# Setting aside the outputs of three expert pairs in DRAM and adding them per token by indirect DMA

## The chip, the cores and the metric

One program on one NeuronCore of a Trainium2 chip. The metric is the device time in microseconds of one execution. TensorE is called PE below, VectorE DVE, ScalarE ACT, GpSimd POOL, SyncE SP; a small q behind a name is that engine's instruction queue.

## The reference, cut to what matters

The program computes a two-layer block (`first_block`) and after it a second two-layer block whose layers end in a mixture of experts. Only the first expert stage (layer 0 of `second_block`, called `moe0`) is touched. It takes 512 tokens of width 1024 (256 of the sequence `xl`, 256 of the context `xc`), and gives each the two best of 32 experts:

```python
def hier_moe(xf, w_rg, b_rg, w_re, b_re, w1, w3, w2):
    ...
    gate = jax.nn.softmax(top_v, axis=-1) * g_val
    expert = g_idx * EXPERTS_PER_GROUP + top_i
    ...
    def expert_block(args):
        xblk, e = args
        return (jax.nn.silu(xblk @ w1[e]) * (xblk @ w3[e])) @ w2[e]
    ...
    out = jnp.zeros((T + 1, D), yb.dtype).at[row_tok].add(yb * row_gate[:, None].astype(yb.dtype))
```

`w1[e]` and `w3[e]` are 1024 x 512, `w2[e]` is 512 x 1024, all float32, so each is 2048 KB. In the layer the result is added to the residual with a gate row each for the two halves of the tokens:

```python
            f = hier_moe(jnp.concatenate([hl2, hc2], axis=0), *moe_args)
            xl = xl + g2_l * f[:B * L].reshape(B, L, D)
            xc = xc + g2_c * f[B * L:].reshape(B, Lc, D)
```

## The kernel before, in words

Every engine runs one instruction list, written by hand; semaphores order them. Class `Experts` holds the expert stages: `Experts(0, 4, ...)` is `moe0` (`nt` = 4 tiles of 128 tokens), `Experts(1, 2, ...)` is `moe1`. In `moe0` the 32 experts are worked through in 16 pairs (`self.groups` = 16, `self.lanes` = 2): the 128 partitions of a pair are 64 slots for tokens of the one expert and 64 for the other (`cap` = 64). A pair needs six weight tiles of 2048 KB, two each of w1, w3 and w2; SP loads all 96 in the order of their use into nine places in SBUF (`load_weights`, L2604), each as soon as PE has done with the tile that lay there nine tiles earlier (`done_with`). The second halves of the last two tiles come from `load_last_parts` (L2620).

For pair c PE does, in this order (`pe`, `pe_hidden`, `pe_turn`, `pe_out`, `pe_combine`):

1. the two hidden products w1 and w3 (L2693, 32 matmuls each, `hid1.c` and `hid3.c`); each waits for its two weight tiles
2. the transposes of the next pair's input rows (L2666, `turn`)
3. `pe_combine` of the pair before, six products of eight (L2758)
4. the transposes of the gated hidden values (L2706, `hidt`), and the other two products of `pe_combine`
5. the product with w2 (L2721, `out`), into two PSUM banks

`pe_combine` spreads the 128 output rows of a pair over the tokens: for each of four token tiles and two halves of the width, one 128 x 128 matrix of zeros and ones (`PICK`, slots by tokens) times the gated output rows `YW`, into one PSUM bank. DVE adds each of the eight results to the residual `X` (L3128, `add`). Beside it DVE makes for each pair the product of the hidden values (L3136, `prod`), a copy of half of the turned rows (L2995), `PICK` (L3148, `pick`), and `YW`: the output times the slot's gate and the gate row `GB` of the sequence (`yx`) and of the context (`yc`), four instructions (L3121).

POOL's queue fetches the input rows of a pair by indirect DMA from `expert_inputs` (L3216), two pairs ahead; the list holds one token number for each slot, and a number out of bounds for an empty one, which is left out. ACT does the silu and two copies for each pair. A block for tokens beyond the 64 slots (`n_over`) stands behind the pairs.

After `moe0` come the attention (`at`) and `moe1`, whose weights are loaded by the same SP list.

Of the kernel before, what the change touches and what calls it, by code (L numbers as in the profile page):

```python
# [15 lines left out]
F32 = mybir.dt.float32  # L16
I32 = mybir.dt.int32
U32 = mybir.dt.uint32
ALU = mybir.AluOpType
ACT = mybir.ActivationFunctionType  # L20
AXX = mybir.AxisListType.X

P = 128
D = 1024
# [10 lines left out]
RING = 5  # L35
PAIRS = NE // 2
NO_TOKEN = 16384

# [144 lines left out]
def build_program(nc, a, out, table, PARAM_AT, stop=None):  # L185

    ctx = ExitStack()
    with ctx:
        def sb(name, cols, dt=F32):
            return ctx.enter_context(nc.sbuf_tensor(name, [P, cols], dt))  # L190
# [4 lines left out]
        X = sb("resid", 4 * D)[:, :].rearrange("p (t d) -> p t d", t=4)  # L195
# [23 lines left out]
        def cst(name, rows=P):  # L219
            o, n = CONST_AT[name]  # L220
            return CST[0:rows, o:o + n]
# [3 lines left out]
        def upto(who, key):  # L225
            return table.get((who, key), 1)
# [135 lines left out]

        mod_dram = nc.dram_tensor("mod_rows", (2, 2, 6 * D), F32, kind="Internal").ap()
        xm_dram = nc.dram_tensor("expert_inputs", (4 * P, D), F32, kind="Internal").ap()
        OVF, EIDX = sb("overflow_blocks", 20, I32), sb("expert_index", 32, U32)
        GWK = sb("choice_gates", 8)
        LIST = sb("token_of_slot", PAIRS, I32)
# [2102 lines left out]
        class Experts:  # L2470
            def __init__(self, layer, nt, following):
# [21 lines left out]
                self.slots_turned, self.slots_of = s("over_slots_turned"), s("over_slots_copied")  # L2493
                self.block, self.made, self.added = s("over_outputs_copied"), s("over_sums_ready"), s("over_sums_added")
                self.o_loaded, self.o_rows = s("over_loaded"), s("over_inputs_loaded")
                self.w = [a[f"w{j}_2"][layer] for j in (1, 3, 2)]
                self.rb = RB[:, 0:2 * nt].rearrange("p (t k) -> p t k", t=nt)

# [155 lines left out]
            def pe_turn(self, te, c):  # L2654
                pe, p, L, b = te.eng, te.p, self.L, c % 2
                pe.wait_ge(self.rows_in[b], 16 * (c // 2) + 16 * b)
                if c >= 1:
                    pe.wait_ge(sems["act"], upto("act", f"{L}.xt0.{c - 1}"))
                    pe.wait_ge(sems["dve"], upto("dve", f"{L}.xt1.{c - 1}"))
                if c >= 3:  # L2660
                    pe.wait_ge(sems["dve"], upto("dve", f"{L}.add{2 * self.nt - 1}.{c - 3}"))
                if c >= 2 and self.nt == 2:
                    pe.wait_ge(sems["dve"], upto("dve", f"{L}.add1.{c - 2}"))
                for hf in range(2):
                    for j in range(4):
                        m = pe.transpose(PS[:, hf, P * j:P * j + P], XG[:, b, 512 * hf + P * j:512 * hf + P * j + P], ident)  # L2666
                    p.step(m, f"{L}.turn{hf}.{c}")
# [30 lines left out]
            def pe_out(self, te, c):  # L2698
# [6 lines left out]
                for j in range(4):  # L2705
                    m = pe.transpose(PS[:, 4, P * j:P * j + P], HP[:, j::4], ident)  # L2706
                p.step(m, f"{L}.hidt.{c}")
                if c >= 1 and not ending:
                    self.pe_combine(te, c - 1, (2 * self.nt - 2, 2 * self.nt - 1))
                if ending:  # L2710
                    pe.matmul(PS[:, 6, 0:384], ident, CST[:, 0:384], start=True, stop=True)
# [59 lines left out]
            def pe(self, te):  # L2771
# [75 lines left out]
                for c in range(self.groups):  # L2847
                    self.pe_hidden(te, c, 0)
                    if c >= 1 and self.nt == 2:
                        self.pe_combine(te, c - 1, range(2 if c < self.groups - 1 else 4))  # L2850
                    if (c, self.nt) == (self.groups - 1, 2):
                        for _ in range(8):
                            pe.matmul(PS[:, 6, :], ident, CST[:, 0:512], start=True, stop=True)
                    self.pe_hidden(te, c, 1)
                    late = self.nt == 2 and c == 0
                    if c + 1 < self.groups and not late:
                        self.pe_turn(te, c + 1)
                    if c == 0:
                        self.pe_slot_gates(te)
                    elif self.nt == 4:  # L2860
                        self.pe_combine(te, c - 1, range(2 * self.nt - 2))
                    if c == 1:
                        pe.wait_ge(sems["dve"], upto("dve", L + ".over"))
                        n = pe.value_load(OVF[0:1, 16:17], min_val=0, max_val=15)
                    self.pe_out(te, c)
                    if late:
                        self.pe_turn(te, 1)
# [129 lines left out]
            def dve(self, dv, p):  # L2997
# [116 lines left out]
                do(dv.tensor_scalar(self.EO[:, 0:16], self.EO[:, 0:16], float(NE - 1), None, ALU.min))  # L3114
                do(dv.tensor_copy(OVF[0:1, 0:17], self.EO[:, 0:17]), L + ".over")

                def weighted(c, n, kind):
                    if kind == 0:
                        dv.wait_ge(sems["pe"], upto("pe", f"{L}.out{n}.{c}"))
                    cols = slice(512 * n, 512 * n + 512)  # L3120
                    p.step(dv.scalar_tensor_tensor(out=self.YW[kind][:, cols], in0=PS[:, 6 + n, :], scalar=SLOT_GATE[:, c:c + 1],  # L3121
                                                   in1=GB[:, kind, cols], op0=ALU.mult, op1=ALU.mult), f"{L}.{('yx', 'yc')[kind]}{n}.{c}")

                def add(c, i, *keys):
                    t, n = self.units[i]
# [4 lines left out]
                for c in range(self.groups):  # L3130
# [9 lines left out]
                    if c == 0:  # L3140
                        dv.wait_ge(sems["pe"], upto("pe", f"{L}.gates"))
                        p.step(dv.tensor_copy(SLOT_GATE[:, 0:self.groups], PS[:, 5, 0:self.groups]))
                        p.settle()
                        dv.wait_ge(gate_loaded[1 + 2 * l], 32 - 16 * l)
                    else:
                        for i in range(early, 2 * nt):
                            add(c - 1, i)
                    p.step(dv.tensor_tensor(self.PICK[:, 0:nt, :], cst("iota").unsqueeze(1).to_broadcast([P, nt, P]),  # L3148
                                            TOKEN_IN[:, c, 0:nt].unsqueeze(2).to_broadcast([P, nt, P]), ALU.is_equal), f"{L}.pick.{c}")
                    if c == 1:  # L3150
                        n_over = dv.value_load(OVF[0:1, 16:17], min_val=0, max_val=15)
                    for n in range(2):
                        for kind in range(nt // 2):
                            if (c, n, kind) != (last, 1, 1):
                                weighted(c, n, kind)
                        if (c, n, nt) == (last, 0, 2):
                            add(c, 0)
                            add(c, 1)
# [47 lines left out]
            def pool(self, po):  # L3206
# [7 lines left out]
                for c in range(1, self.groups):  # L3214
                    po.wait_ge(sems["pe"], upto("pe", f"{L}.turn1.{max(c - 2, 0)}"))
                    po.indirect_dma_start(XG[:, c % 2, :], None, xm_dram[:, :], bass.IndirectOffsetOnAxis(ap=LIST[:, c:c + 1], axis=0),  # L3216
                                          bounds_check=4 * P - 1, oob_is_err=False).then_inc(self.rows_in[c % 2], 16)

        moe = [Experts(0, 4, "n.mix1" if on("at") else None), Experts(1, 2, None)] if on("moe0") else None

# [165 lines left out]
```

## Time and profile before

| | before |
|---|---|
| median of 3 runs | 2138.15 us (2138.04 to 2141.18) |
| profiled execution, its own time | 2141.29 us |
| span of its instructions | 2139.5 us |
| busy: PE, DVE, ACT, POOL | 1924.0, 981.5, 316.4, 37.7 us |
| mean granted clock of PE | 0.955 of full |

The profiled execution is 3.14 us above the median. Busy time is an average over stages with different limits: the span is read stage by stage. On the trace `moe0`'s pairs lie between 1055.3 us (first hidden product) and 1518.7 us (end of the last w2 product), `moe1`'s from 1695 us to nearly the end. Times within the span count from its start.

### The profile page before, as it was taken

What the parts mean: (1) busy time and instruction counts of PE and PEld (TensorE: products, weight loads), DVE (VectorE), ACT (ScalarE), POOL (GpSimd) and SP (SyncE); (2) the same over time, 40 slices, a digit from 0 to 9 for tenths busy, and PEclk for the clock granted to TensorE, in tenths of its full rate; (3) what the DMA queues carried; (4) which work ended last, traced back from release to release, by engine and by line L of the source; (5) the groups of instructions that cost most, each with busy time, mean ns of one, the idle gap of its engine ahead of it and who ended that gap; (6) DMA issues with size and microseconds to landing.
All of it is one profiled execution on the core that took longest, in us unless ns stands there. A gap on an engine that the chain in (4) does not pass through costs nothing.

```text
span 2139.5 us, 22172 instructions
## 1 busy us (share of the span) xinstructions
PE 1924.0 (90%) x9047; PEld 1042.9 (49%) x9047; DVE 981.5 (46%) x1771; ACT 316.4 (15%) x716; POOL 37.7 (2%) x52
## 2 busy tenths in 40 slices
PE   8999999999999999999999999999999955565557
PEld 5558874455578844785643333333446521111112
DVE  3337878446468885645523333333565400110111
ACT  2221110214311102101300000000225200000000
POOL 0000000000000000000000000000000000000000
PEclk9999999999999999999999999999999977777779
DMA  9337885433078855421799999999731899999998
GB/s 356 138 132 267 286 303 217 145 105 118 8 260 291 300 207 179 145 91 60 298 426 427 426 427 426 427 426 426 285 117 55 315 426 426 426 427 425 427 426 345
DMA packets 147687, 610.63 MB, mean 285 GB/s; under 512 B 14610, under 2 KB 65490, under 8 KB 123137
## 3 DMA queue, kind: packets, MB, share of 16 engines
q1 hardware_dynamic: 141920, 595.85, 71.0%
q0 software_dynamic: 5568, 13.24, 1.7%
q8 instruction: 74, 1.21, 0.2%
q14 instruction: 29, 0.23, 0.0%
q10 hardware_dynamic: 96, 0.10, 0.0%
HBM read 610.60 MB, written 4.33 MB: 287 GB/s over the span
## 4 chain that ended last, share of the span: by engine, by line
PE 78%; DMA 15%; DVE 3%; ACT 2%; issue 1%; SPq 1%; DVEq 0%
PE psum L1063 14%; PE psum L2693 14%; PE psum L522 9%; PE psum L2721 7%; DMA ring<-in_w 6%; PE psum L1003 6%; PE psum L2758 5%; PE psum L1882 4%; DMA arena<-in_w 4%; DMA consts<-in_w 3%; PE psum L562 3%; PE psum L1969 2%; DMA normed_t<-in_w 1%; PE psum L635 1%; PE psum L1356 1%
## 5 line engine op out<-in xcount | busy, mean ns | idle before, releaser
L1063 PE MATMUL psum<-normed_t,ring 128*128 128x256 f32 x1408 | 306.4, 380 | 0.0
L1063 PEld LDWEIGHTS psum<-normed_t,ring 128*128 128x128 f32 x1408 | 266.9, 190 | 43.5 <-issue 7.2
L2693 PE MATMUL psum<-ring,arena 128*32 128x512 f32 (+1 forms) x720 | 211.1, 670 | 62.0 <-DMA arena<-in_w 23.6
L915 DVE SCALAR_TENSOR_TENSOR arena<-ring,silu_c,arena 128x1024 f32<-128x1024 f32 x168 | 204.8, 1280 | 0.0
L522 PE MATMUL psum<-ring,normed_t 128*128 128x512 f32 x448 | 198.2, 599 | 2.2 <-issue 0.9
L3128 DVE TENSOR_TENSOR resid<-resid,psum 128x512 f32<-128x512 f32 x160 | 110.0, 688 | 184.3 <-PE psum L2758 184.3
L2693 PE MATMUL psum<-consts,arena 128*32 128x512 f32 (+1 forms) x288 | 146.0, 665 | 19.0 <-DMA arena<-in_w 19.0
L3136 DVE TENSOR_TENSOR scaled<-scaled,psum 128x512 f32<-128x512 f32 x24 | 16.5, 688 | 318.2 <-PE psum L2693 318.2
L2693 PE MATMUL psum<-arena 128*32 128x512 f32 (+1 forms) x328 | 108.8, 655 | 30.9 <-DMA ring<-in_w 30.9
L522 PEld LDWEIGHTS psum<-ring,normed_t 128*128 128x128 f32 x448 | 84.5, 192 | 105.2 <-issue 104.3
L2693 PEld LDWEIGHTS psum<-ring,arena 128*32 128x32 f32 (+1 forms) x720 | 56.5, 131 | 142.4 <-issue 142.4
L2758 PE MATMUL psum<-consts 128*128 128x512 f32 x256 | 115.3, 593 | 0.0
L2721 PE MATMUL psum<-ring,consts 128*32 128x512 f32 x224 | 70.3, 718 | 21.4 <-DMA arena<-in_w 13.8
L2952 ACT ACTIVATE scaled<-psum 128x512 f32<-128x512 f32 x24 | 14.3, 597 | 489.4 <-PE psum L2693 489.4
L2693 PE MATMUL psum<-ring,consts 128*64 128x512 f32 x288 | 83.8, 593 | 0.7 <-issue 0.7
L2721 PE MATMUL psum<-ring,scaled 128*64 128x512 f32 x352 | 78.0, 595 | 0.8 <-ACT scaled L2957 0.8
L3121 DVE SCALAR_TENSOR_TENSOR consts<-psum,consts,rows_bcast 128x512 f32<-128x512 f32 x64 | 45.2, 748 | 71.1 <-PE psum L2721 71.1
L2693 PE MATMUL psum<-normed_t,arena 128*32 128x512 f32 (+1 forms) x128 | 68.5, 697 | 9.6 <-DMA ring<-in_w 9.1
L2758 PEld LDWEIGHTS psum<-consts 128*128 128x128 f32 x256 | 46.2, 190 | 48.3 <-issue 43.2
L1094 ACT ACTIVATE arena<-psum,params 128x256 f32<-128x256 f32 x44 | 24.8, 565 | 271.2 <-PE psum L1063 271.2
L2693 PEld LDWEIGHTS psum<-arena 128*32 128x32 f32 (+1 forms) x328 | 29.0, 130 | 69.9 <-issue 69.9
L3121 DVE SCALAR_TENSOR_TENSOR scaled<-psum,consts,rows_bcast 128x512 f32<-128x512 f32 x16 | 12.0, 751 | 104.9 <-PE psum L2721 104.9
(569 smaller groups left out, 2851.2 us busy)
## 6 DMA issues: line engine op xcount, KB each, us to landing
ring<-in_w SPq DMA_DIRECT2D x96, 2048.0 KB, 29.7
arena<-in_w SPq DMA_DIRECT2D x36, 2048.0 KB, 29.6
consts<-in_w SPq DMA_DIRECT2D x28, 2048.0 KB, 31.5
ring<-in_w_mod SPq DMA_DIRECT2D x24, 2048.0 KB, 7.9
ring<-in_ffn_w_up SPq DMA_DIRECT2D x44, 1024.0 KB, 7.7
normed_t<-in_w SPq DMA_DIRECT2D x18, 2048.0 KB, 30.0
ring<-in_ffn_w_down SPq DMA_DIRECT2D x10, 2048.0 KB, 7.9
ring<-in_ab_w_in SPq DMA_DIRECT2D x6, 2048.0 KB, 15.9
```

The costliest lines, as they stand in the source:

```text
L522: m = te.eng.matmul(PS[:, bank, 0:n], src[:, k0 + k, P * t:P * t + P], w[:, k, :], start=(k == 0), stop=(k == kc - 1))
L562: m = pe.matmul(PS[:, bank, :], HT[:, k, P * t:P * t + P], w[:, k, :], start=(k == 0), stop=(k == KC - 1))
L915: ins = dv.scalar_tensor_tensor(out=acc, in0=w, scalar=sc, in1=acc, op0=ALU.mult, op1=ALU.add)
L1003: m = pe.matmul(PS[:, b, :].rearrange("p (a n) -> p a n", a=2), left(j), right(i, j), start=j == 0, stop=j == 10)
L1063: m = pe.matmul(PS[:, b, 256 * hf:256 * hf + 256], w[:, hf, k, P * cc:P * cc + P], HT[:, k, 0:T], start=(k == 0), stop=(k == KC - 1))
L1882: m = pe.matmul(PS[:, b, 256 * q:256 * q + 256], left[:, k, P * q:P * q + P], right[:, k, :], start=first and (q, k) == (0, 0), stop=(q, k ...
L1969: m = pe.matmul(PS[:, b, :], left[:, k, P * q:P * q + P], right[:, k, :], start=first and k == 0, stop=k == 3, skip_group_check=not first)
L2693: m = pe.matmul(PS[r, 2 + q, :], self.XT[c % 2][k // 4][:, k % 4, r], self.weights(c, q, h, FE * k, FE), start=k == 0, stop=k == KC - 1)
L2721: m = pe.matmul(PS[r, 6 + n, :], self.HGT[:, j, r], self.weights(c, 2, h, D * j + 512 * n, 512), start=j == 0, stop=j == 3)
L2758: m = pe.matmul(PS[:, self.unit_bank[i], :], self.PICK[:, t, :], self.YW[t // 2][:, 512 * n:512 * n + 512], start=True, stop=True)
L3121: p.step(dv.scalar_tensor_tensor(out=self.YW[kind][:, cols], in0=PS[:, 6 + n, :], scalar=SLOT_GATE[:, c:c + 1], in1=GB[:, kind, cols], op0 ...
L3128: p.step(dv.tensor_tensor(xr, xr, PS[:, self.unit_bank[i], :], ALU.add), f"{L}.add{i}.{c}", *keys)
```

## The change

The output rows of pairs 0, 1 and 2 (experts 0 to 5) are no longer spread by PE. DVE writes them, times the slot gate alone, to `YW[c % 2]`; POOL's queue copies them to a DRAM tensor `outputs_aside` of 3 x 128 rows. Each token knows for each of its two choices in which row its output lies (`AIDX`, out of bounds where the expert is none of the first six). In pairs 4 to 11 POOL's queue issues one indirect DMA for each of the eight (token tile, choice) that picks these rows into a zeroed stage `STAGE` (part of `arena`), and DVE multiplies it by the gate row, adds it to `X` and zeroes it again.

```diff
+ASIDE = 3
...
-                if c >= 3:
+                if c >= 3 and c - 3 >= self.aside:
                     pe.wait_ge(sems["dve"], upto("dve", f"{L}.add{2 * self.nt - 1}.{c - 3}"))
...
-                if c >= 1 and not ending:
+                if c - 1 >= self.aside and not ending:
                     self.pe_combine(te, c - 1, (2 * self.nt - 2, 2 * self.nt - 1))
...
-                    elif self.nt == 4:
+                    elif self.nt == 4 and c - 1 >= self.aside:
                         self.pe_combine(te, c - 1, range(2 * self.nt - 2))
...
+                if self.aside:
+                    for t in (0, 2):
+                        hits = self.TM.rearrange("p t k e -> p (t k e)").rearrange("p (t k r) -> p t k r", t=2, k=2)
+                        do(dv.tensor_tensor(hits, self.HR[:, t:t + 2], cst("iota")[:, 1:1 + cap].unsqueeze(1).unsqueeze(1).to_broadcast([P, 2, 2, cap]),
+                                            ALU.mult))
+                        do(dv.tensor_reduce(self.st[:, t:t + 2], hits, AXX, ALU.add))
+                    p.step(dv.tensor_scalar(self.qq, self.st, 0.0, float(NO_TOKEN), ALU.is_equal, ALU.mult))
+                    do(dv.scalar_tensor_tensor(out=self.st, in0=c_if, scalar=float(cap), in1=self.st, op0=ALU.mult, op1=ALU.add))
+                    do(dv.scalar_tensor_tensor(out=self.AIDX[:, 0:2 * nt].rearrange("p (t k) -> p t k", t=nt), in0=self.st, scalar=-1.0, in1=self.qq,
+                                               op0=ALU.add, op1=ALU.add), f"{L}.aside_at")
...
+                def aside(c, n):
+                    if n == 0 and c >= 2:
+                        dv.wait_ge(self.aside_written[c - 2], 16)
+                    dv.wait_ge(sems["pe"], upto("pe", f"{L}.out{n}.{c}"))
+                    p.step(dv.tensor_scalar(self.YW[c % 2][:, 512 * n:512 * n + 512], PS[:, 6 + n, :], SLOT_GATE[:, c:c + 1], None, ALU.mult),
+                           f"{L}.yc{n}.{c}")
+
+                def take_aside(i):
+                    t, k = self.aside_steps[i]
+                    dv.wait_ge(self.aside_in, 16 * i + 16)
+                    do(dv.tensor_tensor(self.STAGE, self.STAGE, GB[:, t // 2, :], ALU.mult))
+                    do(dv.tensor_tensor(X[:, t, :], X[:, t, :], self.STAGE, ALU.add))
+                    p.step(dv.memset(self.STAGE, 0.0), f"{L}.taken{i}")
...
-                    else:
+                    elif c - 1 >= self.aside:
                         for i in range(early, 2 * nt):
                             add(c - 1, i)
...
+                    if 0 <= c - self.aside - 1 < len(self.aside_steps):
+                        take_aside(c - self.aside - 1)
...
+                    if self.aside and c == self.aside:
+                        for written in self.aside_written:
+                            dv.wait_ge(written, 16)
...
+                    if 0 <= c - 3 < self.aside:
+                        po.wait_ge(sems["dve"], upto("dve", f"{L}.yc1.{c - 3}"))
+                        po.dma_start(aside_dram[P * (c - 3):P * (c - 3) + P, :], self.YW[(c - 3) % 2]).then_inc(self.aside_written[c - 3], 16)
+                    i = c - 2 - self.aside
+                    if 0 <= i < len(self.aside_steps):
+                        t, k = self.aside_steps[i]
+                        if i == 0:
+                            for written in self.aside_written:
+                                po.wait_ge(written, 16)
+                            po.wait_ge(sems["dve"], upto("dve", f"{L}.aside_at"))
+                        po.wait_ge(sems["dve"], upto("dve", f"{L}.taken{i - 1}"))
+                        po.indirect_dma_start(self.STAGE, None, aside_dram[:, :],
+                                              bass.IndirectOffsetOnAxis(ap=self.AIDX[:, 2 * t + k:2 * t + k + 1], axis=0),
+                                              bounds_check=self.aside * P - 1, oob_is_err=False).then_inc(self.aside_in, 16)
```

On PE, in pair 1 between the hidden products and the w2 product, the list before has (`consts` holds `PICK` and `YW`, `scaled` the hidden values; line numbers are those of the kernel before):

```order
L2666 MATMUL psum<-consts,arena 128x128 [waits dve_done,act_done,moe0_rows_in0]
L2666 MATMUL psum<-consts,arena 128x128 x7
L2758 MATMUL psum<-consts 128x512 [waits dve_done]
L2758 MATMUL psum<-consts 128x512 [waits act_done,dve_done]
L2758 MATMUL psum<-consts 128x512 [waits dve_done] x4
L2864 TENSOR_LOAD overflow_blocks [waits dve_done]
L2864 ISA x2
L2706 MATMUL psum<-consts,scaled 128x128 [waits dve_done]
L2706 MATMUL psum<-consts,scaled 128x128 x3
L2758 MATMUL psum<-consts 128x512 [waits dve_done] x2
L2721 MATMUL psum<-ring,scaled 64x512 [waits act_done,dve_done,moe0_weights2_loaded,moe0_weights1_loaded]
```

and in the same place the changed one has (its own line numbers, 6 higher here):

```order
L2672 MATMUL psum<-consts,arena 128x128 [waits dve_done,act_done,moe0_rows_in0]
L2672 MATMUL psum<-consts,arena 128x128 x7
L2870 TENSOR_LOAD overflow_blocks [waits dve_done]
L2870 ISA x2
L2712 MATMUL psum<-consts,scaled 128x128 [waits dve_done]
L2712 MATMUL psum<-consts,scaled 128x128 x3
L2727 MATMUL psum<-ring,scaled 64x512 [waits act_done,dve_done,moe0_weights2_loaded,moe0_weights1_loaded]
```

The eight combining matmuls are gone here, and likewise in pairs 2 and 3; from pair 4 on the list is as before. PE's waits for weights stand where they stood.

On POOL's queue, the part for `moe0` before, from the gate rows `rows_bcast` on, is (`expert_inputs<-arena` writes the input rows, `arena<-expert_inputs` fetches those of a pair):

```order
L3224 DMA rows_bcast<-mod_rows 128x1024 [waits dve_done]
L3224 DMA rows_bcast<-mod_rows 128x1024
L3211 DMA expert_inputs<-arena 128x1024 [waits act_done] x4
L3216 DMA arena<-expert_inputs,token_of_slot 128x1024 [waits pe_done,moe0_inputs_written,dve_done]
L3216 DMA arena<-expert_inputs,token_of_slot 128x1024 [waits pe_done] x14
```

and in the changed kernel, the first fetch of rows set aside (L3272) and its neighbours:

```order
L3259 DMA arena<-expert_inputs,token_of_slot 128x1024 [waits pe_done] x2
L3263 DMA outputs_aside<-consts 128x1024 [waits dve_done]
L3259 DMA arena<-expert_inputs,token_of_slot 128x1024 [waits pe_done]
L3263 DMA outputs_aside<-consts 128x1024 [waits dve_done]
L3259 DMA arena<-expert_inputs,token_of_slot 128x1024 [waits pe_done]
L3263 DMA outputs_aside<-consts 128x1024 [waits dve_done]
L3272 DMA arena<-outputs_aside,expert_index 128x1024 [waits dve_done,moe0_aside2_written,moe0_aside1_written,moe0_aside0_written]
L3259 DMA arena<-expert_inputs,token_of_slot 128x1024 [waits pe_done]
L3272 DMA arena<-outputs_aside,expert_index 128x1024 [waits dve_done]
```

Eleven transfers are added to the fifteen fetches: three writes of 512 KB, and eight fetches, each behind a fetch of input rows and behind the DVE step that has emptied the stage.

## Rows read from the trace of the kernel before

**Rows 1.** The page's second part, the span in 40 slices of 53.5 us

```profile
PEclk9999999999999999999999999999999977777779
DMA  9337885433078855421799999999731899999998
GB/s 356 138 132 267 286 303 217 145 105 118 8 260 291 300 207 179 145 91 60 298 426 427 426 427 426 427 426 426 285 117 55 315 426 426 426 427 425 427 426 345
```

**Rows 2.** Busy time by stretch: two pairs, an early and a late one

```profile
core 0: us, PE busy (x) PEld busy (x) DVE busy (x) ACT busy (x) POOL busy (x), PEclk, DMA share, GB/s
1108.90:1138.00 29.10, 29.10 (x126) 11.06 (x124) 10.31 (x15) 1.79 (x3) 0.99 (x1) 1.00 1.01 427
...
1430.80:1460.70 29.90, 29.32 (x128) 11.48 (x124) 10.32 (x15) 1.79 (x3) 0.00 (x0) 1.00 1.00 427
```

**Rows 3.** Chain that ended last, pair 2: start us, us, what

```profile
1108.87 13.73 PE psum L2693 x64
...
1123.63 5.16 PE psum L2758 x12
...
1129.25 1.72 PE psum L2758 x4
1130.97 7.02 PE psum L2721 x32
```

**Rows 4.** The same chain, in pairs 13 and 15

```profile
1437.68 0.57 issue
...
1490.10 6.87 PE psum L2693 x30
1496.97 0.06 issue
1497.03 7.09 PE psum L2693 x32
...
1511.66 7.02 PE psum L2721 x32
```

**Rows 5.** Landing of tile 15 (last w3 tile of pair 2)

```profile
L2604 SPq DMA_DIRECT2D arena<-in_w x1: 328/328/328, 1086.6 to 1086.6; - x1
...
DMA to landing us min/median/max: 18.7/18.7/18.7
```

**Rows 6.** The same for tile 93 (last w3 tile of pair 15)

```profile
L2604 SPq DMA_DIRECT2D ring<-in_w x1: 327/327/327, 1467.7 to 1467.7; - x1
...
DMA to landing us min/median/max: 29.3/29.3/29.3
```

**Rows 7.** The page's group of w2 products: busy us, mean ns, idle before them

```profile
L2721 PE MATMUL psum<-ring,scaled 128*64 128x512 f32 x352 | 78.0, 595 | 0.8 <-ACT scaled L2957 0.8
```

**Rows 8.** DMA queues and issues between 1100 and 1400 us: MB, share of 16 engines

```profile
q1 hardware_dynamic: 8582, 124.98, 98.1%
q0 software_dynamic: 1570, 2.82, 2.5%
...
arena<-expert_inputs,token_of_slot POOLq DMA_INDIRECT x10, 10.3
```

**Rows 9.** Writes of input rows to DRAM, from their issue to landing

```profile
DMA to landing us min/median/max: 13.3/13.9/15.5
```

**Rows 10.** DVE's instructions in order of time, pairs 0 and 3

```profile
1059.05 0.42 DVE L3098 TENSOR_TENSOR small<-scaled 128x256 f32<-128x256 f32 x1
...
1069.24 0.69 DVE L3136 TENSOR_TENSOR scaled<-scaled,psum 128x512 f32<-128x512 f32 x1 [6.00 <-PE psum L2693]
...
1163.73 1.41 DVE L3121 SCALAR_TENSOR_TENSOR consts<-psum,consts,rows_bcast 128x512 f32<-128x512 f32 x2 [2.31 <-PE psum L2721]
```

**Rows 11.** Busy time by stretch in moe1: PE waiting for weights, and after it

```profile
1719.30:1733.00 13.70, 0.00 (x0) 0.00 (x0) 0.69 (x1) 0.18 (x1) 0.99 (x1) 0.67 1.01 429
...
1748.40:1758.40 10.00, 5.87 (x32) 1.61 (x36) 0.00 (x0) 0.00 (x0) 0.00 (x0) 0.51 1.01 418
```

More of the change, by code:

```diff
@@ L364, in build_program @@
         xm_dram = nc.dram_tensor("expert_inputs", (4 * P, D), F32, kind="Internal").ap()
+        aside_dram = nc.dram_tensor("outputs_aside", (ASIDE * P, D), F32, kind="Internal").ap()
         OVF, EIDX = sb("overflow_blocks", 20, I32), sb("expert_index", 32, U32)
@@ L2495, in __init__ @@
                 self.o_loaded, self.o_rows = s("over_loaded"), s("over_inputs_loaded")
+                self.aside = ASIDE if nt == 4 else 0
+                self.aside_written, self.aside_in = [s(f"aside{i}_written") for i in range(self.aside)], s("aside_rows_in")
+                self.aside_steps = [(t, k) for t in range(nt) for k in range(2)] if nt == 4 else []
+                self.STAGE, self.AIDX = Z[:, 2048:3072], EIDX
                 self.w = [a[f"w{j}_2"][layer] for j in (1, 3, 2)]
@@ L3144, in dve @@
                         dv.wait_ge(gate_loaded[1 + 2 * l], 32 - 16 * l)
-                    else:
+                    elif c - 1 >= self.aside:
                         for i in range(early, 2 * nt):
                             add(c - 1, i)
-                    p.step(dv.tensor_tensor(self.PICK[:, 0:nt, :], cst("iota").unsqueeze(1).to_broadcast([P, nt, P]),
-                                            TOKEN_IN[:, c, 0:nt].unsqueeze(2).to_broadcast([P, nt, P]), ALU.is_equal), f"{L}.pick.{c}")
+                    if self.aside and c == 1:
+                        dv.wait_ge(self.xm_written, 16 * nt)
+                        p.step(dv.memset(self.STAGE, 0.0), f"{L}.taken-1")
+                    if 0 <= c - self.aside - 1 < len(self.aside_steps):
+                        take_aside(c - self.aside - 1)
+                    if c >= self.aside:
+                        p.step(dv.tensor_tensor(self.PICK[:, 0:nt, :], cst("iota").unsqueeze(1).to_broadcast([P, nt, P]),
+                                                TOKEN_IN[:, c, 0:nt].unsqueeze(2).to_broadcast([P, nt, P]), ALU.is_equal), f"{L}.pick.{c}")
                     if c == 1:
                         n_over = dv.value_load(OVF[0:1, 16:17], min_val=0, max_val=15)
+                    if self.aside and c == self.aside:
+                        for written in self.aside_written:
+                            dv.wait_ge(written, 16)
                     for n in range(2):
+                        if c < self.aside:
+                            aside(c, n)
+                            continue
                         for kind in range(nt // 2):
```

## The prediction

> **What bounds the stage now.** I began with the slices of the page, to see which resource is full where the change works. Through all of `moe0` (the 21st to the 28th slice) the 16 DMA engines are at nine tenths or more and move 426 to 427 GB/s [rows 1]; PE's granted clock is 1.00, its level of 2.4 GHz [rows 2]. The two stretches of one pair then show that both DMA and PE are full: in pair 2 PE is busy for all of 29.10 us and the DMA share is 1.01 at 427 GB/s; in pair 13 the pair takes 29.90 us, PE is busy for 29.32 of it, and DMA is as full as before [rows 2]. Busy shares cannot tell the two apart, so I looked at who is ahead of whom. Six tiles of 2048 KB are 12.58 MB, which at 427 GB/s take 29.5 us, plus the fetch of the next input rows; PE's own work is 29.12 us for a pair (1108.87 to 1137.99) [rows 3]. DMA is the slower of the two by some 0.8 us a pair (29.9 against 29.1), and what hides this is a lead: nine tiles lie in SBUF when the stage starts.
>
> The lead can be read off the landings. Tile 15, the last w3 tile of pair 2, is issued at 1086.6 and lands 18.7 later, at 1105.3 [rows 5]; PE starts its product 6.87 us into the pair's 13.73 us of hidden products, at 1115.7 [rows 3]: 10.4 us ahead of need. Tile 93, the last w3 tile of pair 15, lands at 1467.7 + 29.3 = 1497.0 [rows 6], and PE starts at 1497.03 [rows 4]: nothing is left. The chain shows the same, with "issue" of 0.57 us at pair 13 and 0.06 us at pair 15 in front of the w3 product, and none in pair 2 [rows 3, 4]. An issue wait has no releaser in the trace; the landing time names it. So PE runs on its own pace until the lead is spent, about pair 11, and on DMA's after that; at the last pair PE's own chain (1490.10 + 6.87 = 1496.97) and the landing (1497.0) fall together.
>
> From there to the end of the last w2 product PE works for 1511.66 + 7.02 - 1497.03 = 21.65 us [rows 4], and nothing of it is removed: pair 14's combination is still spread by PE.
>
> **What the change removes.** PE loses eight products of 512 columns in pairs 1, 2 and 3: 5.16 + 1.72 = 6.88 us each [rows 3], 20.6 us in all. Not all comes free: the last two products, behind `hidt`, covered ACT's copy of the turned hidden values. In pair 0, where nothing is combined, PE waited 0.8 us for it, the only such wait of 352 products [rows 7]. That leaves 3 x (6.88 - 0.8) = 18.2 us. DVE loses eight additions and two of four gated writes a pair; it is busy 10.31 of 29.10 us [rows 2], so that is worth nothing by itself. No byte of weights is removed, and SP's waits are already answered early: DMA is full from pair 1 on, so an earlier issue only lengthens the queue. PE's 18.2 us are therefore turned into waiting. The lead of 10.4 us at pair 2 is spent by pair 3, and the rest appears as idle time before hidden products in pairs 3 and 4, a few us at a time, and about 1 us a pair behind.
>
> **What it adds to DMA.** Three writes of 128 rows of 4 KB, 1.573 MB. Eight fetches that together bring each filled slot of pairs 0 to 2 once. The trace tells how many are filled: between 1100 and 1400 us the POOL queue moved 2.82 MB in 1570 packets [rows 8]; a fetch is 128 rows and 16 completions, 144 packets, so this is 10.9 fetches of 0.259 MB (63 rows). Three pairs make 0.78 MB. The sum is 2.35 MB.
>
> The price: q0 had 2.5% of 300 us for its 2.82 MB, 2.66 us for each MB, and q1 98.1% for 124.98 MB, 2.35 us for each MB [rows 8]. The first contains the tiny packets of the empty slots, of which the new fetches have more, so I take it: 2.35 x 2.66 = 6.25 us. At q1's rate it is 5.5 us. No write to DRAM stands in a stretch where DMA was full; the nearest are the writes of the input rows, 13.3 to 15.5 us from issue to landing [rows 9] against 10.3 us for a fetch of half as many rows [rows 8]. The landing takes less than twice as long for twice the rows, so nothing here speaks for a dearer byte; if a written row cost twice a fetched one, 4.2 us are added, 10.4 in all. If writes were wholly covered by reads in flight, only the fetches count: 2.1 us. I take 6.25, since the share 1.01 leaves no hole for them.
>
> The Trainium skill, "DMA: Bandwidth & Descriptors", Queues, rings and completion order, has the engines go round robin between the queues that hold work, and its Where 436 GB/s comes from puts the ceiling of all together at 435 GB/s. By the latter the 2.35 MB would cost 5.4 us; the trace agrees with a ceiling, at 427.
>
> **Where it lands.** All of it falls between pair 0's end and pair 11, before tile 93. That tile lands at 1497.0 + 6.25 = 1503.25, the w3 product starts there instead of at 1497.03 (+6.2), and the 21.65 us behind it stay. The attention and `moe1` follow with the same lists, and all their loads wait for PE or DVE steps of this stage, so they shift by the same 6.2 us.
>
> **Steps costed at nothing.** The slot numbers: two multiplications and two sums of 128x256 at 0.42 us and three small steps, about 2.3 us, behind `over` in pair 0, where DVE idles 6.00 us before `prod` [rows 10]; were that gone, PE's lead would pay, then nothing. The eight takes: two operations of 128x1024, twice a 128x512 of 0.69 us each, and a memset of at most as much, 4.1 us, in a place where DVE has 2.31 us until the w2 product's first half [rows 10]; the gated writes then come up to 2 us late, and their reader, the next combination, is a hidden phase of 13.7 us away. POOL: in pair 2 it waits for `yc1.2` and the landing of the third write (14 us), with the fetch for pair 6 behind it, whose reader is three pairs away. DVE in pair 3 waits for the same landing at some 25 us after the write's issue: cover 10 us. Each take waits for a fetch issued one pair earlier: 10.3 us of 29.
>
> The sum: 6.25 - 0.06 = +6.2 us. Against the profiled execution's 2141.29 us this is 2147.5; that one is 3.14 us above the median, so on the median of 2138.15 us it is 2144.4.
>
> **Rivals.**
> 1. *The added traffic is hidden* (writes beside reads, 2.1 us or less): 2138 to 2141. For it: a write uses the other side of SBUF and DRAM. Against: the engines' own time is full. 0.19.
> 2. *PE is the bound after all, faster.* Then the removed 18.2 us show in full: 2138.15 - 18.2 = 2120, or partly. Decides: whether tile 93 lands before PE wants it. Against: 1497.0 against 1497.03. It would need a DMA stream that speeds up when slots free earlier, for which 426 to 427 GB/s in eight slices [rows 1] leaves nothing. 0.06.
> 3. *PE's clock falls in its new waits.* In `moe1`, after a wait of 13.70 us without a matmul, a stretch of 10 us was granted 0.51, that is 1.2 GHz [rows 11]; ten such us cost 5 us of PE work. The new waits in pairs 3 and 4 are some 2 to 5 us each. If the clock fell there, PE has 0.8 to 1.4 us a pair to win back until pair 15, 8 us in all, and no end moves; only if it fell repeatedly, or in pair 15, would it add 3 to 10 us: 2147 to 2154. 0.07. The Trainium skill, "TensorE: Matmul & The Clock Gate", says that a wait for DMA between bursts brings the slower clock back; what it would make of the time here is this rival's.
> 4. *A new wait on DVE or POOL* (a take whose rows are late holds `pick` and the gated writes, and PE's next combination), or writes at double price: 2149 to 2155. 0.09.
>
> My forecast, +3 to +9 us, has the remaining 0.59.
>
> **The numbers.** A measurement here tells about 0.2%, 4.3 us, from no change. The range 2140.5 to 2149.5 reaches from fetches alone to writes at double price and leaves out 2 in 10. Faster 0.06; within 0.2%: rival 1 and 0.05 of the forecast, 0.24; slower: 0.70.
>
> **What the changed profile would show.** Right: DMA share 1.01 and 427 GB/s through the stage; q0 about 2.35 MB more; the w3 product of pair 15 starts at about 1503.2 and 21.7 us of PE lead to the end; PE busy some 20 us less and idle as much more, most of it in pairs 3 and 4 before L2699. Wrong: slices of `moe0` below 420 GB/s, a last w3 tile that lands before 1500, or gaps before L2764 or L2672, which would be DVE's or POOL's.

## The result and the profile after

| | before | after |
|---|---|---|
| median | 2138.1 us (14 runs, 2134.79 to 2144.91) | 2144.68 us (14 runs, 2141.4 to 2145.86) |
| profiled span | 2139.5 us | 2142.6 us |
| busy PE, DVE, ACT, POOL | 1924.0, 981.5, 316.4, 37.7 us | 1907.7, 986.9, 316.0, 47.9 us |
| ratio after / before | | 1.0027, 95% interval 1.0018 to 1.0035 |

The change makes the kernel slower by 5.8 us (3.8 to 7.5; this is the ratio times the median before, while the two medians lie 6.6 apart), for 16.3 us less of busy PE. The forecast was +6.2, 2144.4 us.

The spans alone would say +3.1 us. They mix in 3 us that the two executions differ by before `moe0` begins, so the stage has to be taken by itself. The chain of the changed kernel (start us, us, what; line numbers are 6 higher than before for PE, so L2699 are the hidden products, L2727 the w2 product, L2764 the combination):

```profile
1052.19 13.79 PE psum L2699 x61
...
1115.23 0.60 ACT scaled L2963
1115.83 0.25 issue
1116.08 7.09 PE psum L2727 x32
1123.16 0.68 issue
1123.84 7.09 PE psum L2699 x32
1130.93 4.21 issue
1135.14 9.40 PE psum L2699 x32
...
1146.96 7.09 PE psum L2727 x32
1154.04 2.01 issue
1156.06 8.78 PE psum L2699 x32
1164.84 1.33 issue
```

and its end:

```profile
1492.37 6.87 PE psum L2699 x30
1499.25 0.01 issue
1499.26 7.09 PE psum L2699 x32
1506.35 5.35 PE psum L2764 x12
...
1513.89 7.02 PE psum L2727 x32
```

The first hidden product starts at 1052.19, where that of before starts at 1055.34; the last w3 product starts 447.07 us later, before 1497.03 - 1055.34 = 441.69 us [rows 4]. That is +5.4 us. From it to the end of the last w2 product it is 1513.89 + 7.02 - 1499.26 = 21.65 us, to the hundredth what it was. So the loss of the stage lies in when PE may start its last w3 product, and that is the landing of tile 93, at 1469.8 + 29.4 = 1499.2:

```profile
L2610 SPq DMA_DIRECT2D ring<-in_w x1: 328/328/328, 1469.8 to 1469.8; - x1
...
DMA to landing us min/median/max: 29.4/29.4/29.4
```

PE no longer combines in pairs 1 to 3: pair 2 goes from the transposes through 0.60 us of ACT's copy, now bare, to the w2 product. Then the lead is gone: from pair 3 on, "issue" stands before the hidden products, 0.68, 4.21, 2.01, 1.33 us. Over the whole stage PE's waits are (who waited for what: us in total, times, longest us):

```profile
PE psum L2699 <- issue: 18.4, 13, 4.2
PE psum L2727 <- ACT scaled L2963: 2.6, 3, 1.0
PE psum L2727 <- DVE consts L3185: 0.9, 1, 0.9
```

Before, the first of these was 1.7 us in 3 waits. The third line stands in pair 3, the last that lost its combination, and is ACT's copy as well, not DVE's `pick`, which the profile names because it ended last:

```profile
1146.10 0.60 ACT L2963 ACTIVATE scaled<-psum 128x512 f32<-128x512 f32 x1 [0.34 <-PE psum L2712]
...
1146.96 1.51 PE L2727 MATMUL psum<-ring,scaled 128*64 128x512 f32 x6 [0.89 <-DVE consts L3185]
```

PE's list has no wait for `pick` at this place, and PE starts 0.26 us after the copy's end, as it does in pair 2 (1115.83 and 1116.08). The gain on PE is there, and it is all waited away. DMA stays as full as it was; between 1100 and 1400 us it carries less of the weights and more of POOL's queue, which answers to [rows 8]:

```profile
DMA packets 11389, 127.79 MB, mean 426 GB/s; under 512 B 2740, under 2 KB 2740, under 8 KB 3872
...
q1 hardware_dynamic: 8446, 122.97, 96.5%
q0 software_dynamic: 2931, 4.64, 4.1%
```

Over the whole program q0 moves 15.67 MB in 7152 packets; before it was 13.24 MB in 5568:

```profile
q0 software_dynamic: 7152, 15.67, 2.0%
```

The difference is 2.43 MB (forecast 2.35) in 1584 packets, eleven transfers of 144. The eight fetches are issued by POOL's queue in pairs 3 to 10 (1135.9 to 1369.5 us), each one pair before DVE takes its rows.

### The profile page after: what moved, and what is told of

It is laid out like the page before. It is cut to its first block, busy times and chain, and to the rows that moved or that the text cites. A ratio compares the mean times of both kernels' runs of the same rounds, so it can differ in the third digit from the quotient of the medians.

```text
span 2142.6 us, 22072 instructions
## 1 busy us (share of the span) xinstructions
PE 1907.7 (89%) x8999; PEld 1039.5 (49%) x8999; DVE 986.9 (46%) x1770; ACT 316.0 (15%) x716; POOL 47.9 (2%) x63
## 3 DMA queue, kind: packets, MB, share of 16 engines
q0 software_dynamic: 7152, 15.67, 2.0%
## 4 chain that ended last, share of the span: by engine, by line
PE 77%; DMA 15%; DVE 3%; issue 2%; ACT 2%; SPq 1%; DVEq 0%
PE psum L2699 14%; PE psum L1065 14%; PE psum L524 9%; PE psum L2727 7%; DMA ring<-in_w 6%; PE psum L1005 6%; PE psum L2764 4%; PE psum L1884 4%; DMA arena<-in_w 4%; DMA consts<-in_w 3%; PE psum L564 3%; PE psum L1971 2%; DMA normed_t<-in_w 1%; PE psum L637 1%; PE psum L1358 1%
## 5 line engine op out<-in xcount | busy, mean ns | idle before, releaser
L2699 PE MATMUL psum<-ring,arena 128*32 128x512 f32 (+1 forms) x720 | 214.1, 678 | 70.6 <-DMA arena<-in_w 24.5
L524 PE MATMUL psum<-ring,normed_t 128*128 128x512 f32 x448 | 196.2, 594 | 2.1 <-issue 0.9
L3159 DVE TENSOR_TENSOR resid<-resid,psum 128x512 f32<-128x512 f32 x136 | 93.4, 687 | 179.0 <-PE psum L2764 179.0
L2699 PE MATMUL psum<-consts,arena 128*32 128x512 f32 (+1 forms) x288 | 146.6, 668 | 20.2 <-DMA arena<-in_w 19.5
L2699 PE MATMUL psum<-arena 128*32 128x512 f32 (+1 forms) x328 | 108.6, 653 | 28.6 <-DMA ring<-in_w 28.6
L2699 PEld LDWEIGHTS psum<-ring,arena 128*32 128x32 f32 (+1 forms) x720 | 57.6, 133 | 149.8 <-issue 149.8
L2764 PE MATMUL psum<-consts 128*128 128x512 f32 x208 | 93.7, 593 | 0.0
L2727 PE MATMUL psum<-ring,consts 128*32 128x512 f32 x224 | 71.0, 734 | 21.8 <-DMA arena<-in_w 14.0
L2699 PE MATMUL psum<-ring,consts 128*64 128x512 f32 x288 | 84.2, 593 | 3.3 <-issue 3.2
L2958 ACT ACTIVATE scaled<-psum 128x512 f32<-128x512 f32 x24 | 14.3, 597 | 493.6 <-PE psum L2699 493.6
L2727 PE MATMUL psum<-ring,scaled 128*64 128x512 f32 x352 | 78.0, 595 | 2.6 <-ACT scaled L2963 1.8
L2699 PE MATMUL psum<-normed_t,arena 128*32 128x512 f32 (+1 forms) x128 | 67.6, 689 | 9.2 <-DMA ring<-in_w 7.5
L2699 PEld LDWEIGHTS psum<-arena 128*32 128x32 f32 (+1 forms) x328 | 29.0, 130 | 67.6 <-issue 67.6
L2699 PEld LDWEIGHTS psum<-consts,arena 128*32 128x32 f32 (+1 forms) x288 | 36.2, 130 | 50.2 <-issue 49.9
L564 PE MATMUL psum<-ring,normed_t 128*128 128x512 f32 x128 | 58.7, 600 | 0.0
```

Of the source, the lines that this page charges most:

```text
L524: m = te.eng.matmul(PS[:, bank, 0:n], src[:, k0 + k, P * t:P * t + P], w[:, k, :], start=(k == 0), stop=(k == kc - 1))
L564: m = pe.matmul(PS[:, bank, :], HT[:, k, P * t:P * t + P], w[:, k, :], start=(k == 0), stop=(k == KC - 1))
L2699: m = pe.matmul(PS[r, 2 + q, :], self.XT[c % 2][k // 4][:, k % 4, r], self.weights(c, q, h, FE * k, FE), start=k == 0, stop=k == KC - 1)
L2727: m = pe.matmul(PS[r, 6 + n, :], self.HGT[:, j, r], self.weights(c, 2, h, D * j + 512 * n, 512), start=j == 0, stop=j == 3)
L2764: m = pe.matmul(PS[:, self.unit_bank[i], :], self.PICK[:, t, :], self.YW[t // 2][:, 512 * n:512 * n + 512], start=True, stop=True)
L3159: p.step(dv.tensor_tensor(xr, xr, PS[:, self.unit_bank[i], :], ALU.add), f"{L}.add{i}.{c}", *keys)
```

## The experiments

All differences are from the ratio to the kernel before, run on the same chip, times its median. In the kernels whose expert outputs are other values, the number of extra blocks in `moe1` is also set to zero, which it is in the kernel before: other values could route tokens otherwise there.

**The traffic by itself.** PE and DVE do all that they did before, and the DMA traffic of the change is added, with DVE's small steps for the slot numbers that the fetches use; `taken` is replaced by the landing of the fetch before.

```diff
-                    elif self.nt == 4 and c - 1 >= self.aside:
+                    elif self.nt == 4:
                         self.pe_combine(te, c - 1, range(2 * self.nt - 2))
...
-                        po.dma_start(aside_dram[P * (c - 3):P * (c - 3) + P, :], self.YW[(c - 3) % 2]).then_inc(self.aside_written[c - 3], 16)
+                        po.dma_start(aside_dram[P * (c - 3):P * (c - 3) + P, :], CST[:, 0:D]).then_inc(self.aside_written[c - 3], 16)
...
-                        po.wait_ge(sems["dve"], upto("dve", f"{L}.taken{i - 1}"))
+                        po.wait_ge(sems["dve"], upto("dve", f"{L}.pick.{c - 2}"))
+                        if i:
+                            po.wait_ge(self.aside_in, 16 * i)
```

> The kernel before, with PE's and DVE's work on all pairs unchanged and the change's DMA traffic beside it: three writes of 512 KB (from a constant table) and the eight fetches, which nobody reads; nothing of the result is left out. Theory (the DMA stream is the bound, each byte costs): +5.5 to +6.5 us, the same as the change itself, since PE's saved work was worth nothing. Rival (the loss comes from new waits or from PE's clock, the traffic is hidden): 0 to +1 us.

Measured: 2143.51 against 2137.78 us, ratio 1.0025 (1.0014 to 1.0035), +5.3 us. Its chain, first and last:

```profile
1051.72 13.79 PE psum L2699 x63
...
1491.81 6.87 PE psum L2699 x30
...
1498.73 7.09 PE psum L2699 x32
```

From the first hidden product to the last w3 product are 447.01 us, against 447.07 of the changed kernel and 441.69 of before. PE waited 5.0 us for weights here and 18.4 in the changed kernel, and both end at the same place. The traffic alone makes the whole loss.

**The relief by itself.** The change without its writes and fetches.

```diff
-                    if 0 <= c - 3 < self.aside:
-                        po.wait_ge(sems["dve"], upto("dve", f"{L}.yc1.{c - 3}"))
-                        po.dma_start(aside_dram[P * (c - 3):P * (c - 3) + P, :], self.YW[(c - 3) % 2]).then_inc(self.aside_written[c - 3], 16)
-                    i = c - 2 - self.aside
...
-                                              bounds_check=self.aside * P - 1, oob_is_err=False).then_inc(self.aside_in, 16)
...
-                    dv.wait_ge(self.aside_in, 16 * i + 16)
```

> The change without its three writes and eight fetches; PE, DVE and the index steps as in the change. Outputs of experts 0 to 5 are left out of the result. Theory: the time before, within 1.5 us: at most the 1.3 us of waits in the last pairs of before could turn either way. Rival (PE is the bound): -17 us. Rival (the DVE steps or PE's clock cost): +2 us or more.

Measured: 2137.92 against 2137.78 us, ratio 0.9999 (0.999 to 1.0008), -0.2 us (-2.1 to 1.7). 24 of PE's 128 combining products are gone and nothing is gained. The waits say where they went:

```profile
PE psum L2699 <- issue: 15.7, 12, 3.5
PE psum L2727 <- ACT scaled L2963: 2.6, 3, 1.0
PE psum L2727 <- DMA ring<-in_w: 1.2, 1, 1.2
```

In this one trace the last w3 product does start earlier, 440.42 us after the first hidden product where it was 441.69. That is not shown to be the relief: in the first 15 us of the stage, before any product is removed, DMA moved 263 GB/s here and 226 before, which is 1.3 us of its stream. A length of the stage read from a single trace can be off by that much.

**Writes and fetches apart.** The first kernel leaves out the fetches; the second leaves out the writes and fetches the same row numbers from the input rows.

```diff
-                po.indirect_dma_start(self.STAGE, None, aside_dram[:, :],
+                po.indirect_dma_start(self.STAGE, None, xm_dram[:, :],
```

> The change with its three writes, without the eight fetches (outputs of experts 0 to 5 left out of the result). Theory: +3.7 to +4.2 us (384 rows of 4 KB). Rival (writes are hidden beside reads): 0 to +1. Rival (a written row costs twice a fetched one): +8.

> The change with its eight fetches (same row numbers, but from the input rows), without the writes (outputs of experts 0 to 5 replaced by other rows in the result). Theory: +2.0 to +2.6 us (some 190 to 210 rows of 4 KB and the empty packets). Rival (only writes cost): 0. Rival (the fetches hold up DVE or POOL): +4 or more.

Measured: writes alone 1.002 (1.0011 to 1.003), +4.3 us (2.4 to 6.4); fetches alone 1.0012 (1.0003 to 1.0021), +2.6 us (0.6 to 4.5). Both intervals leave out zero and hold what was expected; hidden writes and writes at double price, 8 us, are out. The two add up to 6.9, above the 5.8 of the whole, within their intervals. From the first hidden product to the last w3 product their traces take 3.0 and 2.8 us more than that of before, 5.9 in all for the changed kernel's 5.4. The price of a write can be read more closely in the changed kernel. Between 1103 and 1112 us nothing but the second write runs on POOL's queue:

```profile
q1 hardware_dynamic: 233, 3.33, 86.4%
q0 software_dynamic: 144, 0.52, 14.3%
```

14.3% of 9 us for 0.52 MB are 2.5 us for each MB. A byte written to DRAM costs the DMA engines about what a fetched one does (2.66 in [rows 8], small packets of empty slots included).

**DMA relieved.** Half of each w2 tile of `moe0` is loaded, in the kernel before and in the changed one.

```diff
                 o = 0
+                if self.nt == 4 and n // self.lanes % 3 == 2:
+                    sp.dma_start(self.slots[i][0][:, 0:2048], src[:, 0:2048]).then_inc(self.w_loaded[i], 16)
+                    return
                 for part in self.slots[i]:
```

> The kernel before with only half of each w2 tile loaded in the first expert stage (the rest of the product uses what lies in the buffer, so the expert outputs are other values): 10.5 MB a pair, 24.6 us of DMA against 29.1 of PE. Theory: PE is the bound, only the 1.3 us of waits in the late pairs go: -1 to -3 us. If DMA were the bound by much, some -60 us.

> The changed kernel with the same halved w2 loads (same remark on the values). Theory: with DMA relieved the change pays: pairs 1 to 3 shorten from 29.1 to 23.3 us each, -17 us against the same halving of the kernel before, so -18 to -20 against before. Rival (the aside scheme itself holds PE up through DVE, POOL or clock): less than -10.

Measured: before with half the w2 bytes 0.9991 (0.9982 to 1.0), -1.9 us; the changed kernel with them 0.9913 (0.9899 to 0.9926), -18.6 us. The change is now worth -18.6 + 1.9 = -16.7 us. From the first hidden product to the end of the last w2 product the two traces take 460.47 and 442.90 us, 17.6 less. PE's waits in the stage of the second:

```profile
PE psum L2730 <- ACT scaled L2966: 2.6, 3, 1.0
PE psum L2730 <- DVE consts L3191: 0.9, 1, 0.9
```

No wait for weights is left. What remains is the price on PE's side: ACT's copy laid bare in pairs 0 to 3 (the second line is pair 3's again: the copy ends at 1139.95 and PE starts at 1140.20). PE's work lost 3 x 6.88 = 20.6 us, and these waits are 3.5 us where the kernel before had 0.8: 17.9 us, next to the 17.6 of the traces. That leaves no visible price for the traffic. The DMA share over this stage is 0.92:

```profile
1053.00:1496.00 443.00, 439.47 (x1949) 171.29 (x1945) 170.22 (x266) 29.73 (x51) 25.19 (x26) 1.00 0.92 375
```

So the mechanism of the change works, and DVE and POOL do not hold it up. It is the full DMA stream that takes the gain and charges for the bytes.

**More and fewer pairs.** `ASIDE = 6` and `ASIDE = 1`.

> The change with six pairs set aside instead of three (384 more rows written, about twice the rows fetched, still eight fetches). Theory: proportional to bytes, +12 us (11 to 13) against before. Rival (PE relief counts): less than +6. Rival (waits): above +15.

> The change with one pair set aside instead of three (128 rows written, about 65 fetched, eight fetches). Theory: +2.0 to +2.6 us against before, a third of the change and the empty packets of the eight fetches. Rival (a fixed cost of the scheme, not of its bytes): as much as with three pairs, +6.

Measured: six pairs 1.0061 (1.0047 to 1.0075), +13.0 us; one pair 1.001 (1.0001 to 1.002), +2.1 us. With three pairs at +5.8 this is 2.1, 1.9 and 2.2 us a pair. The bytes added on POOL's queue are 0.82, 2.43 and 4.76 MB, and the last w3 product comes 1.7, 5.4 and 11.3 us later in the stage than before: the loss goes with the bytes. Eight fetches are issued each time, so a large fixed cost of the scheme would show with one pair. With six pairs PE waits 33.8 us for weights:

```profile
PE psum L2699 <- issue: 33.8, 16, 4.2
```

**Where PE's work does count.** The kernel before without the combination of pair 14, which PE does behind the last w3 product.

```diff
-                    elif self.nt == 4:
+                    elif self.nt == 4 and c < self.groups - 1:
                         self.pe_combine(te, c - 1, range(2 * self.nt - 2))
...
-                if c >= 1 and not ending:
+                if c >= 1 and not last:
                     self.pe_combine(te, c - 1, (2 * self.nt - 2, 2 * self.nt - 1))
```

DVE's eight additions of these products are left out too.

> The kernel before without the combination of pair 14 (its outputs are left out of the result), which PE does in pair 15 behind the landing of the last w3 tile. Theory: PE's work counts only there, in the 21.65 us behind the last w3 landing: -6 us (6.88 less 0.8 of exposed ACT copy). Against this the same removal in pairs 1 to 3 is worth nothing. Rival (DMA bounds even the tail): 0 to -2.

Measured: 0.9975 (0.9965 to 0.9984), -5.3 us. Eight products are worth 5.3 us here; 24 of them in pairs 1 to 3 were worth nothing. Its chain at the end:

```profile
1493.96 7.10 PE psum L2693 x32
...
1501.09 0.70 DVE scaled L3139
...
1503.47 7.09 PE psum L2721 x32
```

From the w3 product to the end of the w2 product are 16.60 us in place of 21.65; of the 5.35 + 1.72 = 7.07 us that the eight products take in pair 15, 2.0 come back as the waits for DVE's product and ACT's copy that the combination had covered.

**An earlier start of the DMA stream.** In the trace of before (columns as in [rows 2]), DMA has little to do while PE does the first hidden product, since the next tile waits for a place:

```profile
1055.60:1063.00 7.40, 7.40 (x38) 2.50 (x36) 6.65 (x35) 0.60 (x1) 2.07 (x2) 1.00 0.37 136
```

(share 0.37, 136 GB/s). Tiles 9 and 10 take the places of the two tiles that this product reads. Here they are loaded in quarters, each when PE has read that quarter.

```diff
+                if self.nt == 4 and n in (9, 10):
+                    if n == 9:
+                        for part in range(4):
+                            sp.wait_ge(sems["pe"], upto("pe", f"{self.L}.hid1.0" if part == 3 else f"{self.L}.hid1part{part}"))
+                            for m_ in (9, 10):
+                                cols = slice(1024 * part, 1024 * part + 1024)
+                                sp.dma_start(self.slots[m_ - 9][0][:, cols], self.source(m_)[:, cols]).then_inc(self.w_loaded[m_ - 9], 16)
+                    return
...
+                    if self.nt == 4 and (c, q) == (0, 0) and k in (1, 3, 5):
+                        p.step(m, f"{L}.hid1part{k // 2}")
```

> The kernel before, with the loads of tiles 9 and 10 (first two of the pairs whose place is freed by the first hidden product) issued in quarters, each as soon as PE has used that quarter: the DMA engines, idle from 1055.6 to some 1064 us in the trace of before, start up to 5 us earlier; all later landings move forward. Nothing is left out. Theory: in before PE has only 1.3 us of DMA waits in the whole stage, so -1 to -1.5 us. Rival (DMA alone is the bound): -4 to -5 us.

> The same early release in the changed kernel, where PE waits about 19 us for weights. Theory: the whole DMA head start counts, -4 to -5 us against the changed kernel, +1.5 to +2.5 against before. Rival (the change is bound by something else too): as little as in the kernel before, -1.

> Early release and one pair set aside instead of three: PE gets 5.8 us of lead, DMA gets 5 us of head start and about 2.3 us of traffic. Theory: the later of the two bounds moves by -2 to -3.5 us against before, a version faster than both. Rival (PE relief is never worth anything): as the early release alone, -1.3, plus 2.3, so +1.

Measured: in the kernel before 0.9989 (0.998 to 0.9998), -2.4 us; in the changed one 1.001 (1.0001 to 1.0019), +2.1 us, that is -3.7 against the change's +5.8; with one pair set aside 0.9989 (0.998 to 0.9998), -2.4 us. The same stretch at the start of the stage now has a share of 0.88:

```profile
1053.00:1060.50 7.50, 7.50 (x38) 2.49 (x36) 6.71 (x36) 0.60 (x1) 2.07 (x2) 1.00 0.88 295
```

In the kernel before, PE has no wait for weights left in the stage with the early release, and from the first hidden product (1052.84) to the end of the last w2 product it now takes 460.5 us instead of 463.3:

```profile
1506.29 7.02 PE psum L2732 x32
```

The expected gain of 1 to 1.5 us was too small: it is 2.9 us in this trace. What was left out is the product behind each wait. In the late pairs of before, five w3 products stood behind a wait (0.43, 0.69, 0.57, 0.01 and 0.06 us), and each took 7.09 us, where here, with no wait, the two hidden products together take 13.74, 6.87 each. Waits of 1.76 us and 5 x 0.22 us make 2.9. The kernel before with half the w2 bytes takes the same 460.47 us, so this is PE's own pace, and at the end of the stage the DMA stream kept the kernel before 2.9 us above it.

In the changed kernel the same head start is worth more, as expected of one that waits for weights in nearly every pair: its stage takes 464.12 us instead of 468.71, 4.6 less. The intervals of the two gains overlap, and two single traces that differ by 1.7 us are a weak witness, so this is likely and not proven.

The version with one pair set aside was expected to be faster than both, and is not. Its -2.4 us lies in the range that was named (-2 to -3.5), and the +1 of the rival is excluded, but the early release alone reaches -2.4 as well. In its trace the stage takes 461.23 us, 0.8 more than with the early release alone:

```profile
1051.78 13.79 PE psum L2708 x63
...
1505.99 7.02 PE psum L2738 x32
```

No gain from setting pairs aside is shown even with the head start. The early release by itself has the lowest median of the kernels that leave nothing out, 2135.6 us against 2138.87 us for the kernel before on that chip.

## Why the prediction was right, step by step

- *DMA is the slower of the two, and a lead hides it.* Right. The added traffic alone costs as much as the change (+5.3 of +5.8), and the relief alone gives nothing (0.9999). With half the w2 bytes the relief is worth 16.7 us of the 17.9 that PE's work shrinks by.
- *18.2 us less on PE, all of it waited away.* Right: -16.7 us where DMA is relieved (17.6 in the stage); where it is not, PE waits 16.7 us more for weights (18.4 against 1.7). The 0.8 us a pair for ACT's copy came out at 1.0, 0.9 and 0.9 in pairs 1 to 3. PE busy was forecast at some 20 us less and fell by 16.3: most of the difference is PE at its lower clock, some 4 us (see the last section), which the prediction had only in rival 3.
- *2.35 MB at 2.66 us.* 2.43 MB, of which the written part costs 2.5 us for each MB, as cheap as reads. The term was 6.25 us; the stage shows 5.4, the ratio 5.8. Why the stage shows 0.9 us less than the term is not known; it is within what two traces can differ by. Neither bound (fetches alone 2.1, doubled writes 10.4) was approached.
- *The tail of 21.65 us stays.* To the hundredth.
- *The last w3 tile.* It was forecast to land at 1503.25, and a landing before 1500 was named as a sign of being wrong. It landed at 1499.2, but in a trace whose stage begins 3.15 us earlier. Counted from the first hidden product it is 447.0 us, forecast 447.9, before 441.7, so the sign does not speak against the mechanism; it should have been given from the start of the stage.
- *The rest of the program only shifts.* Behind the stage the two traces take 620.8 and 621.7 us; the kernels here lie between 620.7 and 622.3 without an order by traffic, so this is spread.
- *Most of the idle time in pairs 3 and 4.* Too strong: 0.68 + 4.21 + 2.01 + 1.33 = 8.2 of 18.4 us stand there; the rest is spread over the later pairs at 0.1 to 1.8 us each.
- *The DVE steps are hidden.* Right. A take came out cheaper than costed, 1.22 + 1.22 + 0.91 us against 4.1. The first two gated writes follow without a pause, so they come somewhat late; before the next two DVE idles again, 0.90 us:

```profile
1212.09 1.22 DVE L3151 TENSOR_TENSOR arena<-arena,rows_bcast 128x1024 f32<-128x1024 f32 x1
1213.34 1.22 DVE L3152 TENSOR_TENSOR resid<-resid,arena 128x1024 f32<-128x1024 f32 x1
1214.84 0.91 DVE L3153 MEMSET arena<- 128x1024 f32 x1 [0.28 <-DVE resid L3152]
...
1216.21 1.40 DVE L3138 SCALAR_TENSOR_TENSOR consts<-psum,consts,rows_bcast 128x512 f32<-128x512 f32 x2
1218.51 1.41 DVE L3138 SCALAR_TENSOR_TENSOR consts<-psum,consts,rows_bcast 128x512 f32<-128x512 f32 x2 [0.90 <-PE psum L2727]
```

- *Rival 3, the clock.* Its mechanism did occur, and as worked out it moved no end. See below. Its row was misread, though: the 10 us at 0.51 in [rows 11] do not follow the wait of 13.70 us. The 13.6 us between had 0.88, and the 10 us begin inside a second wait for weights, of 8.15 us, which ends at 1752.54. What ten us at the lower level cost does not depend on it.
- *Rivals 1 and 4*: the traffic is not hidden (writes alone +4.3, at least 2.4), and no landing held up DVE or POOL long enough to reach PE, whose waits in the stage are all for weights or for ACT's copy. Rival 2 is excluded by the interval.

## What to carry to other kernels

Where two resources are both full, compare when a tile lands with when its reader wants it, at the start and at the end of the stage: the shrinking lead names the bound, which busy shares do not. Work taken off the engine that runs ahead turns into waiting, and if it is paid for in the currency of the other (bytes here), the kernel gets slower by about that payment (5.3 us for the traffic alone, 5.8 for the change). Before moving work, ask what stands behind the last landing: eight products there were worth 5.3 us, 24 earlier ones nothing.

## What the runs showed of the hardware

PE's clock fell in the wait of 4.21 us in pair 3, after a stretch at 1.00 in which PE was busy for 14.14 of 15.30 us. The wait itself was granted 0.75 on the mean and the stretch right behind it 0.66, and the w3 product in it took 9.40 us where 7.09 is usual; behind the next wait for weights, of 2.01 us, a product took 8.78 us at 0.80:

```profile
core 0: us, PE busy (x) PEld busy (x) DVE busy (x) ACT busy (x) POOL busy (x), PEclk, DMA share, GB/s
1115.60:1130.90 15.30, 14.14 (x64) 5.18 (x64) 1.50 (x2) 0.22 (x1) 1.62 (x2) 1.00 1.00 424
1130.90:1135.10 4.20, 0.03 (x2) 0.00 (x0) 0.00 (x0) 0.60 (x1) 0.00 (x0) 0.75 1.03 440
1135.10:1142.00 6.90, 6.86 (x22) 2.42 (x24) 0.00 (x0) 0.00 (x0) 1.03 (x1) 0.66 1.02 433
1156.10:1164.80 8.70, 8.70 (x32) 3.08 (x32) 0.00 (x0) 0.00 (x0) 0.00 (x0) 0.80 1.01 432
```

Means between are mixtures of the two levels, 1.2 and 2.4 GHz: the 2.5 us from 1135.0 on were granted 0.50, those from 1140.0 on 1.00. PE lost some 4 us by it (2.31 + 1.69) and had them back by the later pairs, since it is not the bound there. The kernel with the traffic alone had its clock fall too, once and later, behind its longest wait of 1.98 us; the product there took 8.79 us, and the stage ends at the same place:

```profile
1349.20:1352.00 2.80, 2.80 (x10) 1.08 (x12) 0.00 (x0) 0.00 (x0) 0.00 (x0) 0.69 1.00 424
```

The Trainium skill, "TensorE: Matmul & The Clock Gate", HAM oscillation, has waits for DMA between bursts of matmuls bring the slower clock. This trace agrees, with 0.66 behind the wait of 4.21 us. Here the fall cost nothing at the end of the stage, because PE had slack.

POOL's queue shows a second effect without a price here. Seven of the ten fetches of input rows between 1100 and 1400 us start 1.3 us behind a fetch of set-aside rows. The median of the ten from issue to landing is 14.4 us, where it was 10.3 before [rows 8]:

```profile
arena<-expert_inputs,token_of_slot POOLq DMA_INDIRECT x10, 14.4
```
